# Three shared PSUM banks for the up and down projections of the MLP, and later statistics for joining pairs

### Which function is being tuned?

```python
for l in range(DEPTH):                       # 2 layers
    h = rms_norm(x, attn_norm[l])
    mix, ... = mixer(h, ...)                 # window attention, and HGRN2 recurrence with lower bounds lb[l]
    x = x + mix @ w_o[l]
    h = rms_norm(x, mlp_norm[l])
    u = square(relu(h @ w_up[l]))            # 1024 -> 4096
    x = x + u @ w_down[l]                    # 4096 -> 1024
y = rms_norm(x, final_norm)
# lb = cumsum(softmax(hgrn_lower_bounds, axis=0)) - softmax(...)[0:1]: used in the mixer
```

### What was edited?

The banks `UB`, `DB0` and `DB1` become `MB0` to `MB2`, and every up or down group takes the next of the three. The statistics of a joining pair are issued 16 ticks after its reload instead of 9, its transposes 20 instead of 12. The raw lower bounds are loaded to `X[3]` instead of `ft`, and the computation of `lb1` and the exponential of the sinks moves from before the first tile to the sixth load step within that tile. The code shown above under the kernel has the functions in full.

```diff
--- before.py
+++ after.py
@@ -235,8 +235,7 @@
 
         FB = [ps("FB0", [128, 512]), ps("FB1", [128, 512])]
         BB = [ps("BB0", [128, 512]), ps("BB1", [128, 512]), ps("BB2", [128, 512])]
-        UB = ps("UB", [128, 512])
-        DB = [ps("DB0", [128, 512]), ps("DB1", [128, 512])]
+        MB = [ps("MB0", [128, 512]), ps("MB1", [128, 512]), ps("MB2", [128, 512])]
         BK = ['BB0', 'BB1', 'BB2']
 
         P = Prog(nc, es)
@@ -340,18 +339,20 @@
         P.op('sp', lambda e: e.dma_start(out=mrel[:], in_=c_mrel.rearrange("a p n -> p a n")), writes=['mrel'], dma='c20')
         P.op('sp', lambda e: e.dma_start(out=mkd[:], in_=c_mkd.rearrange("a p n -> p a n")), writes=['mkd'], dma='c21')
         P.op('sp', lambda e: e.dma_start(out=esink[:].rearrange("p l h -> p (l h)"), in_=sinks.rearrange("l h -> (l h)").unsqueeze(0).partition_broadcast(128)), writes=['esink'], dma='c11')
-        lbr = ft[:, 0:1024].rearrange("p (l c) -> p l c", l=2)
-        P.op('sp', lambda e: e.dma_start(out=ft[:, 0:1024], in_=lbraw.rearrange("l c -> (l c)").unsqueeze(0).partition_broadcast(128)), writes=[QA, E1], dma='c12')
+        lbr = X[3][:].rearrange("p (l c) -> p l c", l=2)
+        P.op('sp', lambda e: e.dma_start(out=X[3][:], in_=lbraw.rearrange("l c -> (l c)").unsqueeze(0).partition_broadcast(128)), writes=['X3'], dma='c12')
         P.op('sp', lambda e: e.dma_start(out=fing[:], in_=fin_g.partition_broadcast(128)), writes=['fing'], dma='c10')
         P.op('pe', lambda e: e.transpose(FB[0][:, 0:48], gstage, identf[0:48, 0:48]), reads=[QH, 'identf'], writes=['FB0'])
         P.op('dve', lambda e: e.tensor_copy(out=gT[:], in_=FB[0][:, 0:48]), reads=['FB0'], writes=['gT'])
-        P.op('act', lambda e: e.activation(out=esink[:], in_=esink[:], func=AF.Exp), reads=['esink'], writes=['esink'])
-        P.op('dve', lambda e: e.tensor_tensor(out=lb1[:], in0=lbr[:, 0, :], in1=lbr[:, 1, :], op=ALU.subtract), reads=[QA, E1], writes=['lb1'])
-        P.op('act', lambda e: e.activation(out=lb1[:], in_=lb1[:], func=AF.Exp), reads=['lb1'], writes=['lb1'])
-        P.op('dve', lambda e: e.tensor_scalar_add(out=lb1[:], in0=lb1[:], scalar1=1.0), reads=['lb1'], writes=['lb1'])
-        P.op('dve', lambda e: e.reciprocal(out=lb1[:], in_=lb1[:]), reads=['lb1'], writes=['lb1'])
         for i, b in enumerate(BB):
             P.op('dve', lambda e: e.memset(b[:], 0.0), writes=[BK[i]])
+        def lb_start():
+            P.op('act', lambda e: e.activation(out=esink[:], in_=esink[:], func=AF.Exp), reads=['esink'], writes=['esink'])
+            P.op('dve', lambda e: e.tensor_tensor(out=lb1[:], in0=lbr[:, 0, :], in1=lbr[:, 1, :], op=ALU.subtract), reads=['X3'], writes=['lb1'])
+            P.op('act', lambda e: e.activation(out=lb1[:], in_=lb1[:], func=AF.Exp), reads=['lb1'], writes=['lb1'])
+            P.op('dve', lambda e: e.tensor_scalar_add(out=lb1[:], in0=lb1[:], scalar1=1.0), reads=['lb1'], writes=['lb1'])
+            P.op('dve', lambda e: e.reciprocal(out=lb1[:], in_=lb1[:]), reads=['lb1'], writes=['lb1'])
+
         def start_loads(step):
             if step < 0:
                 return
@@ -360,6 +361,7 @@
             elif step == 4:
                 load_w_o(0)
             elif step == 5:
+                lb_start()
                 load_wu(0, 0, 0)
                 load_wd(0, 0, 0)
                 P.op('pool', lambda e: e.dma_start(out=mc0[:], in_=c_mc0), writes=['mc0'], dma='cb2')
@@ -1119,8 +1121,8 @@
                 for _ in make_hT(xacc[0:np_, slot, :], xk_, 3 + t['l'], hTm[:, :, slot * 128:slot * 128 + np_], ['hm%d' % slot, 'hm%d' % slot], np_):
                     pass
                 done()
-            later(9, st)
-            later(12, tr)
+            later(16, st)
+            later(20, tr)
 
         def mlp():
             nseg = len(SEGS)
@@ -1138,17 +1140,17 @@
                     for half in range(2):
                         def dn(s_=s_, half=half, off=off, np_=np_, t_=t_, j_=j_):
                             wd = ring[pslot][1]
-                            di = nxt('db')
+                            di = nxt('mb', 3)
                             def fdn(e):
                                 ins = None
                                 for fc in range(4):
-                                    ins = e.matmul(DB[di][0:np_, :], lhsT=uT[pui][:, fc, off:off + np_], rhs=wd[:, fc, half * 512:(half + 1) * 512], start=(fc == 0), stop=(fc == 3))
+                                    ins = e.matmul(MB[di][0:np_, :], lhsT=uT[pui][:, fc, off:off + np_], rhs=wd[:, fc, half * 512:(half + 1) * 512], start=(fc == 0), stop=(fc == 3))
                                 return ins
-                            P.op('pe', fdn, reads=['uT%d' % pui, 'wd%d_0' % pslot, 'wd%d_1' % pslot], writes=['DB%d' % di])
+                            P.op('pe', fdn, reads=['uT%d' % pui, 'wd%d_0' % pslot, 'wd%d_1' % pslot], writes=['MB%d' % di])
                             P.op('dve', lambda e: e.scalar_tensor_tensor(
-                                out=xacc[0:np_, s_, half * 512:(half + 1) * 512], in0=DB[di][0:np_, :], scalar=rr2[0:np_, s_:s_ + 1],
+                                out=xacc[0:np_, s_, half * 512:(half + 1) * 512], in0=MB[di][0:np_, :], scalar=rr2[0:np_, s_:s_ + 1],
                                 in1=xacc[0:np_, s_, half * 512:(half + 1) * 512], op0=ALU.mult, op1=ALU.add),
-                                reads=['DB%d' % di, 'rr2_%d' % s_, 'xa%d' % s_], writes=['xa%d' % s_])
+                                reads=['MB%d' % di, 'rr2_%d' % s_, 'xa%d' % s_], writes=['xa%d' % s_])
                             if plast and half == 1:
                                 epilogue(t_, s_)
                                 if j_ == len(pc['tiles']) - 1:
@@ -1166,13 +1168,14 @@
                     def up(fc=fc):
                         wu = ring[slot_w][0]
                         ri = nxt('rl')
+                        bi = nxt('mb', 3)
                         def fup(e):
                             ins = None
                             for kc in range(8):
-                                ins = e.matmul(UB[:, 0:ntok], lhsT=wu[:, kc, fc * 128:(fc + 1) * 128], rhs=hTm[:, kc, c0:c0 + ntok], start=(kc == 0), stop=(kc == 7))
+                                ins = e.matmul(MB[bi][:, 0:ntok], lhsT=wu[:, kc, fc * 128:(fc + 1) * 128], rhs=hTm[:, kc, c0:c0 + ntok], start=(kc == 0), stop=(kc == 7))
                             return ins
-                        P.op('pe', fup, reads=['wu%d_0' % slot_w, 'wu%d_1' % slot_w] + hk, writes=['UB'])
-                        P.op('act', lambda e: e.activation(out=rl[ri][:, 0:ntok], in_=UB[:, 0:ntok], func=AF.Relu), reads=['UB'], writes=['rl%d' % ri])
+                        P.op('pe', fup, reads=['wu%d_0' % slot_w, 'wu%d_1' % slot_w] + hk, writes=['MB%d' % bi])
+                        P.op('act', lambda e: e.activation(out=rl[ri][:, 0:ntok], in_=MB[bi][:, 0:ntok], func=AF.Relu), reads=['MB%d' % bi], writes=['rl%d' % ri])
                         P.op('dve', lambda e: e.tensor_tensor(out=uT[ui][:, fc, 0:ntok], in0=rl[ri][:, 0:ntok], in1=rl[ri][:, 0:ntok], op=ALU.mult), reads=['rl%d' % ri], writes=['uT%d' % ui])
                     out.append(up)
                 return out, ntok
```

### What did one profiled run look like?

How to read it: one execution, slowest core, us unless ns; L and a number is a source line. 1 busy time by engine, 2 the same in 40 slices (tenths; PEclk the granted TensorE clock), 3 DMA queues, 4 the chain that set the end, 5 groups by cost and what they waited for, 6 DMA issues and landing times.

```text
span 3295.7 us, 56545 instructions; the slowest of 8 cores (3270.3 to 3295.7 us)
## 1 busy us (share of the span) xinstructions
PE 2694.0 (82%) x17226; PEld 1634.4 (50%) x17529; DVE 1528.9 (46%) x3268; ACT 1373.0 (42%) x3502; POOL 813.5 (25%) x1270
## 2 busy tenths in 40 slices
PE   3685768889999998899978887877766888889966
PEld 1353435555555555555545554544533545455644
DVE  1243434445445456555445444433443545454744
ACT  2443434444554443344434434434434444544331
POOL 3332212222322220132322221212234223342000
PEclk7898979999999999999989998989988989999988
DMA  9488879758552287622333266222241545453754
GB/s 146 88 195 183 189 150 174 148 133 160 110 141 90 58 181 201 171 90 93 126 119 116 71 126 189 89 96 71 90 155 56 175 153 167 147 137 115 202 180 164
DMA packets 205543, 448.71 MB, mean 136 GB/s; under 512 B 28368, under 2 KB 107392, under 8 KB 203136
## 3 DMA queue, kind: packets, MB, share of 16 engines
q1 hardware_dynamic: 132048, 368.78, 34.5%
q0 software_dynamic: 73200, 76.29, 16.9%
HBM read 442.79 MB, written 116.13 MB: 170 GB/s over the span
## 4 chain that ended last, share of the span: by engine, by line
PE 60%; ACT 11%; DMA 10%; issue 8%; DVE 5%; POOL 4%; SPq 1%; ACTq 0%; DVEq 0%; POOLq 0%
PE UB L1172 15%; PE DB L1145 14%; PE FB L412 13%; PE BB L576 5%; DMA xacc<-xp 4%; PE BB L609 2%; PE FB L396 2%; ACT rl L1175 2%; ACT hTm L378 2%; DMA xp<-X 1%; DMA wu<-w_up 1%; PE BB L651 1%; PE BB L650 1%; DMA wu<-wub 1%; ACT hT L378 1%
## 5 line engine op out<-in xcount | busy, mean ns | idle before, releaser
L1172 PE MATMUL UB<-hTm,wu 128*128 128x256 bf16 (+2 forms) x5888 | 785.6, 279 | 226.5 <-ACT rl L1175 152.7
L1145 PE MATMUL DB<-wd,uT 128*128 128x512 bf16 (+1 forms) x2673 | 738.1, 395 | 36.9 <-DVE uT L1176 19.1
L1172 PEld LDWEIGHTS UB<-hTm,wu 128*128 128x128 bf16 x5888 | 561.7, 102 | 409.4 <-issue 289.1
L1176 DVE TENSOR_TENSOR uT<-rl 128x256 bf16<-128x256 bf16 (+2 forms) x736 | 290.4, 395 | 919.3 <-ACT rl L1175 904.9
L1148 DVE SCALAR_TENSOR_TENSOR xacc<-DB,rr,xacc 128x512 f32<-128x512 f32 x720 | 537.2, 746 | 249.1 <-PE DB L1145 200.5
L412 PE MATMUL FB<-w_in_sb,hT 128*128 128x512 bf16 (+1 forms) x2434 | 565.7, 375 | 52.5 <-DVE hT L399 27.6
L1175 ACT ACTIVATE rl<-UB 128x256 bf16<-128x256 f32 (+2 forms) x736 | 272.1, 370 | 724.3 <-PE UB L1172 562.9
L1145 PEld LDWEIGHTS DB<-wd,uT 128*128 128x128 bf16 (+1 forms) x2880 | 276.7, 102 | 270.9 <-issue 71.2
L412 PEld LDWEIGHTS FB<-w_in_sb,hT 128*128 128x128 bf16 x2504 | 247.2, 100 | 290.0 <-issue 78.7
L422 POOL TENSOR_TENSOR ft<-ft 128x512 f32<-128x512 f32 x90 | 113.9, 1266 | 475.0 <-ACT ft L421 474.8
L429 POOL TENSOR_TENSOR ft<-ft,cosp 128x64 f32<-128x64 f32 x43 | 13.7, 317 | 789.6 <-ACT ft L469 772.9
(11 more groups left out here) (206 smaller groups left out, 3531.2 us busy)
## 6 DMA issues: line engine op xcount, KB each, us to landing
wu<-wub SPq DMA_DIRECT2D x198, 512.0 KB, 6.8
wd<-wdb SPq DMA_DIRECT2D x198, 512.0 KB, 5.8
X<-x SPq DMA_DIRECT2D x53, 512.0 KB, 5.4
xp<-X SPq DMA_DIRECT2D x45, 512.0 KB, 3.9
xacc<-xp SPq DMA_DIRECT2D x43, 512.0 KB, 7.2
x<-xacc SPq DMA_DIRECT2D x32, 512.0 KB, 3.0
wub<-w_up POOLq DMA_DIRECT2D x16, 1024.0 KB, 15.6
wdb<-w_dn POOLq DMA_DIRECT2D x16, 1024.0 KB, 24.7
```

The lines of the kernel that those rows point to most:

```text
L1145: ins = e.matmul(DB[di][0:np_, :], lhsT=uT[pui][:, fc, off:off + np_], rhs=wd[:, fc, half * 512:(half + 1) * 512], start=(fc == 0), stop=( ...
L1172: ins = e.matmul(UB[:, 0:ntok], lhsT=wu[:, kc, fc * 128:(fc + 1) * 128], rhs=hTm[:, kc, c0:c0 + ntok], start=(kc == 0), stop=(kc == 7))
L1176: P.op('dve', lambda e: e.tensor_tensor(out=uT[ui][:, fc, 0:ntok], in0=rl[ri][:, 0:ntok], in1=rl[ri][:, 0:ntok], op=ALU.mult), reads=['rl% ...
```

### How long did it take before?

| what | value |
|---|---|
| median of 3 runs | 3291.47 us (3288.1 to 3419.36) |
| profiled execution: time, span | 3296.7 us, 3295.7 us |
| TensorE matmuls busy | 2694.0 us, 82% |
| VectorE, ScalarE, GpSimd busy | 1528.9, 1373.0, 813.5 us (46%, 42%, 25%) |
| granted TensorE clock, mean | 0.916 on the slowest core |
| chain that ended last, by engine | PE 60%, ACT 11%, DMA 10%, issue 8%, DVE 5%, POOL 4% |
| of it, up groups and down groups | 15% and 14% |
| HBM traffic over the span | 170 GB/s |

### Did it help?

The kernel now needs 3.4% less time.

The changed kernel took a median of 3184.0 us (3169.69 to 3413.5, 4 runs); the ratio to the kernel before is 0.9664, with a 95% interval of 0.9565 to 0.9763: faster by 3.4%, or about 111 us of 3291.47 us (78 to 143 us). The highest times of each kernel, and 3250.78 and 3259.92 us of the experiment with the banks alone, are from runs in which one die (a group of four of the cores) shows a lower clock; the ratios leave those runs out. The profiled execution spans 3193.9 us against 3295.7 us. The granted clock of its slowest core is 0.924, against 0.916.

What follows compares the result with a forecast made beforehand. TensorE was taken to set the pace, with part of its 602 us of idle time to win; -75 + 15 - 25 - 8 = -93 us, with about 8 us held off, gave 3206 us, range 3135 to 3262.

Steps and rivals of the forecast that it cites:

- The bound: Whole kernel: TensorE sets the pace, busy 2694 of 3295.7 us; the gain is part of its 602 us of idle time.
- The ups' wait: Up-projections waiting for the Relu to read bank UB, 152.7 us in 103 waits: up to 110 us less, counted as 75.
- The downs' wait: Down groups: distance to bank reuse shrinks from three groups to two, against a 746 ns VectorE read; 15 us added.
- The reload: TensorE's 76.8 us wait for xacc from xp and ScalarE's 82.2 us before the statistics: seven ticks more save 25 us.
- The beginning: Kernel start: the 18.52 us wait for lbraw goes, the w_in transfer is the next bound; 8 us less.
- The way to slower: Joining pairs: eight ticks on 23 pairs, 165 us of lone passes reloading weights, ending near 3340 us; slower given 0.06.
- the 8 us held off for it: Allowance of about 8 us for passes that run with one pair because the second joins later.

### Why was the prediction right?

The main cause of the 3.4% is the shared use of the three banks. With the later statistics put back, so that only the banks and the lower bounds (alone no measured difference) were changed, the kernel took 3208.78 us, a ratio of 0.9732 (0.9702 to 0.9762), or 88 us less. The waits of TensorE for a PSUM bank went from 155.3 to 67.7 us in that run. The later statistics alone gave 42 us (0.9872, 0.9843 to 0.9902), and the lower bounds alone no difference (0.9994, 0.9976 to 1.0012). The parts multiply to 0.961, and the whole was measured at 0.9664 (0.9565 to 0.9763), so nothing shows that they hinder or help each other. The banks without either of the other parts gave 3212.53 us in a single run.

**The bound.** The prediction said that TensorE sets the pace and that the gain is idle time of TensorE between up and down groups. The runs agree in direction and order: with the banks shared and the early statistics, 87.6 us less of bank waits went with 88 us less, and with the same three banks split as two for the ups and one for the downs, 44.1 us more of them went with a kernel 56 us slower. The near equality of 87.6 and 88 us is in part chance: two further changes, worth about 33 us each, cancel in it (next paragraph). The 602 us of idle time that the prediction started from is a little too large, since the trace of that core holds 17226 of 17529 matmuls; no term of its sum uses it.

**The ups' wait, counted at -75 us.** The direction was right and the size too small. The ups waited 152.7 us for their one bank. In the changed kernel they wait 36.4 us for a bank (35.7 us of it behind a down's reader): 116 us less, more even than the bound of 110 us that was worked out from one group of 1.07 us for each wait. The prediction took a third off that bound, because some waits are shorter and because chains of the mixer would take some back. The second reason was sound. With the banks shared and the early statistics, all TensorE waits that the view lists sum to 516.0 us, against 570.9 us before: 55 us less where the bank waits fell by 88, so the others rose by 33 us. Of these, 20 us are three waits of TensorE for work of the mixer (for `KC` 6.7 to 15.8 us, for `kd` 4.9 to 10.1 us, for `ft` 3.1 to 9.0 us), and 13 us are waits of ups and downs put down to work of VectorE and ScalarE that they do not read, which may be bank waits under another name. What the prediction put at nothing is that the matmuls themselves would take less time. The up matmuls took 767.9 us in sum where they had taken 785.6, and on the four cores (1, 3, 5 and 7) whose matmul records are complete in both traces, all matmuls were busy 2685.6 to 2690.9 us, against 2713.5 to 2722.5 us: 26 to 37 us less core by core. The granted clock was 0.923 in the median of either die, against 0.918 before. So the shorter busy time gave back about what the other waits took.

**The downs' wait, counted at +15 us.** It rose from 2.6 to 35.4 us in the changed kernel, 33 us more where 15 us had been counted, and nearly all of it behind a Relu (34.5 us) and not behind the downs' own read. The prediction priced the 746 ns read and a distance, and left out that in a shared turn a down can also stand behind ScalarE. Net, the two bank terms were forecast at -60 us; the bank waits fell by 83.5 us in the changed kernel, and the banks' gain was 88 us.

**The reload, counted at -25 us.** Mis-sized: the later statistics alone gave 42 us. The prediction had two ways for this gain: TensorE's own wait for the reload, and Relus queued in ScalarE behind the waiting statistics. The first is smaller than the slowest cores show (76.8 to 52.5 us): in the median of the eight cores it fell from 72.5 to 57.0 us. The second did not happen: the ups' wait for the Relus stayed at 152.1 us. The term left out is a third. In ScalarE's queue a joining pair's statistics, with their wait for the reload (82.2 us before, 45.4 us with them later), come ahead of reads of the projection banks, and TensorE's transposes of that pair waited for those banks: 48.8 us in the median of the eight cores before, 21.9 us with the later statistics alone, and 49.0 us with the banks shared and the early statistics. The two falls are 15.5 and 26.9 us; all listed waits together fell by 29 us in the median (544.9 to 515.8), since others rose, and the rest of the 42 us lies in shorter matmuls or was not traced. Whether the second came from issuing the statistics later or from the four ticks instead of three that now lie between them and the transposes was not separated.

**The beginning, counted at -8 us.** This step failed. The chain showed 18.52 us of waiting for the raw lower bounds, ahead of the first tile's statistics. The prediction named the `w_in` transfers as the next bound, but did not look up when they land. With the wait gone, the first projection group started at 27.69 us (34.27 us before), 6.6 us earlier, and the groups behind it waited for their parts of `w_in`, the third until 37.76 us for a transfer of 29.86 us issued at 7.66 us. By the last group before the next operation 2.3 us were left (65.35 against 67.68 us). With this part alone, 43.6 us of waiting for `hT` and `w_in` became 41.5 us for `w_in`, and the time was 2 us less, with an interval from 8 us less to 4 us more.

**The way to slower.** The fear was that pairs which join eight ticks later would cause lone passes with weights loaded again, up to 165 us. (By its own sum that ends near 3363 us, and not 3340 us.) The profile counts 198 loads of stored weights in both kernels: not one pass was added, and the 8 us held off for it were not needed.

The forecast of 3206 us, 85 us less than before, lies inside the measured 78 to 143 us less; it stood 26 us from the middle value, 111 us less. Banks and reload were 45 us too small (-60 and -25 against -88 and -42) and 8 us were held off for nothing; against that, the beginning was about 8 us too large, and the parts together gave about 19 us less than the sum of the parts alone, within what the intervals leave open. That misses of both signs left so little is partly luck.

The Trainium skill, page "Perfetto Trace Analysis", section "Optimizing Tensor Performance, Matmuls", says that independent groups of matmuls should rotate through different banks, so that the read of one overlaps the next. The runs agree, with the kernel 2.7% faster with all groups in one turn of three banks, and add a condition: the two-and-one split rotates the ups' banks as well, and was slower by 1.7%, since the downs were left with one bank.

### What carries over to other kernels?

When two kinds of matmul groups alternate and their banks are read by different engines, try all banks in one turn first, and count for every kind how many groups lie between a bank's write and its reuse. In this kernel the kind with the fewest set the wait: one bank for the ups left 152.7 us of waits, one bank for the downs 198.3 us, and three banks shared 67.7 us over both. A wait at the head of the chain is worth only the distance to the next bound, and not only on its first instruction: before pricing its removal, look up when the other operand lands for each group that follows. When work that waits for a transfer is queued on an engine, look at everything behind it: here it was not the Relus but the reads of the projection banks that held TensorE. A count of weight loads in the page tells at once if a later start of some work has added passes.

### What did the runs show of the hardware?

Less idle time of TensorE went with a higher granted clock. The kernels in order of their time, with the median of the cores' clock on the two dies: banks split two and one 0.916 and 0.917, before 0.918 and 0.918, later statistics alone 0.922 and 0.921, banks shared with early statistics 0.923 and 0.923, whole change 0.929 and 0.927. In the stretch from 400 to 800 us it was 0.91 with 2073 weight loads and 0.94 with 2293. The up matmuls of the whole span, the same 5888 of them, took 785.6 us at a mean clock of 0.916 and 769.2 us at 0.924. Which share of this was the clock and which the overlap of matmuls was not separated.
